# Copy of the repeated bias rows behind the index keys' send, and the second query chunk one choice round sooner, in an eight-core decoder layer

### Which function is being tuned?

```python
h = rms_norm(x, norm_g) * (1.0 + scale[:, None]) + shift[:, None]
(a_q, a_kv, a_gate, a_silu, b_in, b_silu,
 c_q, c_kv, c_iq, c_ik, c_iw, c_silu) = split_columns(h @ w_in)
'a_q': rms_norm(a_q.reshape(B, T, A_HEADS, HEAD_DIM), a_qnorm),
...
dots = jax.nn.relu(jnp.einsum('bthd,bsd->bths', qi, kidx).astype(jnp.float32))
score = jnp.einsum('bth,bths->bts', wi.astype(jnp.float32), dots)
top_v, top_i = lax.top_k(score, n_keep)          # n_keep = 256 for the sample
bias = rel_c[t5_bucket(q_pos[None, :, None] - top_i)]
s = jnp.einsum('bthd,btkd->bthk', q, k_g).astype(jnp.float32) * HEAD_DIM ** -0.5 + bias.transpose(0, 1, 3, 2)
```

### Which lines change?

The copy of line 519 is issued behind the send of the index keys (line 530), which waits until ScalarE has cast the index queries and keys. In VectorE's order the second query chunk's scaling (`queries(1)`) now stands behind one round of the sample's choice and ahead of the other, where it stood behind both. Nothing that is computed differs.

```diff
@@ GpSimd
                 gather(pkeys[:, i * KW:(i + 1) * KW], I["pool_keys"], i, s_keys[i % 2])
             pool.dma_start(kwinS[:, :], I["win_keys"]).then_inc(s_kwin, 16)
-            pool.dma_start(d_rep.rearrange("p (h x) -> p h x", h=12), bass.AP(d_rows.tensor, d_rows.offset + SC0, [[0, NQ], [XL, 12], [1, TXL]])).then_inc(b_rep, 16)
...
             pool.wait_ge(qi_ok, 1)
             pool.dma_start(O["ikT"], ikO[:, :]).then_inc(d_out, 16)
+            pool.dma_start(d_rep.rearrange("p (h x) -> p h x", h=12), bass.AP(d_rows.tensor, d_rows.offset + SC0, [[0, NQ], [XL, 12], [1, TXL]])).then_inc(b_rep, 16)
             for blk in (("kcmp", 0), ("kcmp", 1), ("vcmp", 0)):
                 send_keys(blk)
@@ VectorE
             key_norm(1)
-            sample_top(2)
+            sample_top(1)
             queries(1)
+            sample_top(1)
             key_norm(2)
```

### What does the profiler show before the change?

The page is one execution under the profiler, slowest core; times in us unless marked ns, Lnnn a source line. Parts: engine busy times, 40 slices in busy tenths (PEclk is TensorE's granted clock), DMA queues, the critical chain, the costliest instruction groups (busy, mean ns, idle before and its releaser), DMA issues.

```text
span 686.0 us, 9362 instructions; the slowest of 8 cores (662.3 to 686.0 us)
## 1 busy us (share of the span) xinstructions
PE 631.4 (92%) x3984; PEld 496.9 (72%) x3984; DVE 335.4 (49%) x542; ACT 90.0 (13%) x206; POOL 84.6 (12%) x110
## 2 busy tenths in 40 slices
PE   2198999999955999999989999999999999999998
PEld 0185756776731767688979977976756789989998
DVE  1414423011220132148999899499999576522000
ACT  0014212120000001212110000201120132120000
POOL 5400001222100000000400500010012350000000
PEclk9998999999986999999995699999999689999999
DMA  8899987999999946172954657877998776547880
GB/s 251 281 271 333 307 267 224 304 323 317 319 115 221 330 152 232 56 217 71 252 186 126 187 210 253 300 236 230 342 295 304 242 232 194 185 119 247 289 304 26
DMA packets 45785, 160.37 MB, mean 234 GB/s; under 512 B 6611, under 2 KB 7555, under 8 KB 45123
## 3 DMA queue, kind: packets, MB, share of 16 engines
q1 hardware_dynamic: 38880, 139.79, 63.1%
q0 software_dynamic: 5856, 18.74, 11.3%
q10 hardware_dynamic: 1008, 1.25, 0.6%
HBM read 158.45 MB, written 4.14 MB: 237 GB/s over the span
## 4 chain that ended last, share of the span: by engine, by line
PE 67%; DVE 20%; DMA 9%; POOL 2%; issue 1%; ACT 0%; SPq 0%; DVEq 0%
PE bank L805 15%; PE bank L696 14%; PE bank L1206 8%; DMA ring<-in_stream 8%; PE bank L645 7%; DVE wrk L1744 6%; DVE st L1743 6%; PE bank L785 4%; PE bank L601 4%; PE bank L827 2%; POOL raw L496 2%; DVE wkp L1732 2%; DVE st L1731 2%; PE bank L712 1%; DVE rs L1696 1%
## 5 line engine op out<-in xcount | busy, mean ns | idle before, releaser
L805 PEld LDWEIGHTS bank<-hO,ring 128*128 128x128 f32 x1024 | 135.8, 216 | 10.0 <-issue 9.5
L805 PE MATMUL bank<-hO,ring 128*128 128x68 f32 (+1 forms) x1024 | 137.1, 299 | 2.2 <-DVE zqA L1757 2.2
L785 PE MATMUL bank<-hT,ring 128*128 128x258 f32 x448 | 104.6, 387 | 0.0
L696 PE MATMUL bank<-hT,ring 128*128 128x258 f32 x448 | 104.1, 385 | 0.5 <-DMA ring<-in_stream 0.5
L696 PEld LDWEIGHTS bank<-hT,ring 128*128 128x128 f32 x448 | 83.0, 189 | 23.3 <-issue 9.7
L785 PEld LDWEIGHTS bank<-hT,ring 128*128 128x128 f32 x448 | 84.6, 192 | 18.1 <-issue 5.8
L645 PE MATMUL bank<-xt,ring 128*128 128x256 f32 x256 | 63.5, 406 | 21.6 <-DVE xt L1588 18.3
L645 PEld LDWEIGHTS bank<-xt,ring 128*128 128x128 f32 x256 | 50.9, 203 | 39.7 <-DVE xt L1588 20.1
L601 PE MATMUL bank<-ring,cpad 128*32 128x512 f32 x384 | 58.6, 626 | 18.9 <-DMA ring<-in_stream 18.8
L1743 DVE MAX8 st<-wrk 16x8 f32<-16x2052 f32 x32 | 73.2, 2288 | 1.1
L1744 DVE MATCH_REPLACE8 wrk<-st,wrk 16x2052 f32<-16x2052 f32 x32 | 72.6, 2270 | 0.0
(11 more groups left out here) (352 smaller groups left out, 519.2 us busy)
## 6 DMA issues: line engine op xcount, KB each, us to landing
ring<-in_stream SPq DMA_DIRECT2D x250, 512.0 KB, 6.4
hT<-in_xT SPq DMA_DIRECT2D x4, 1032.0 KB, 20.4
ring<-in_stream SPq DMA_DIRECT2D x5, 426.0 KB, 8.6
bias_repeated<-bias_rows POOLq DMA_DIRECT2D x1, 1728.0 KB, 35.5
ring<-in_stream SPq DMA_DIRECT2D x4, 384.0 KB, 6.8
bias<-bias_repeated POOLq DMA_DIRECT2D x12, 128.0 KB, 8.6
out_win_old<-in_win_rows POOLq DMA_DIRECT2D x1, 1016.0 KB, 8.2
xres<-in_x_own POOLq DMA_DIRECT2D x1, 544.0 KB, 7.3
```

The lines of the kernel that those rows point to most:

```text
L696: last = mm(bank[b0 + f][:, 0:HALF], w[:, c0 + x * P:c0 + (x + 1) * P], hT3[:, 4 * q + x, halves[f]], start=(x == 0), stop=(x == 3))
L785: last = mm(bank[b0 + f][:, 0:HALF], w[:, x * P:(x + 1) * P], hT3[:, k, halves[f]], start=(k == 0), stop=(k == KD - 1))
L805: last = mm(b[:, y * n:(y + 1) * n], w[:, x * 512 + y * P:x * 512 + (y + 1) * P], hO3[:, k, NB - n:NB], start=(k == 0 and y == 0), stop=(k ...
```

### How long did it take before?

| what | value |
|---|---|
| time, three runs | 681.1, 681.51, 699.74 us; median 681.51 us |
| profiled execution, its own time | 687.82 us |
| its span, slowest core (core 6) | 686.0 us (cores 662.3 to 686.0) |
| TensorE busy | 631.4 us, 92% |
| VectorE busy | 335.4 us, 49% |
| copy into the repeated rows: size, issue to landing | 1728 KB, 35.5 us |
| ring tile of 512 KB: median issue to landing | 6.4 us, 250 tiles |
| send of the index keys (line 530) issued at | 267.64 us |
| the 12 bias loads (line 539) issued | 326.2 to 331.8 us |
| one round of the sample's choice, mean | 2.288 + 2.270 us |
| DMA share, 270 to 280 us and 280 to 290 us | 0.24 and 0.12 |
| DMA share, 290 to 300, 300 to 310, 310 to 320 us | 0.69, 0.70, 0.29 |
| granted TensorE clock, 199 to 203, 207 to 211, 211 to 216 us | 1.00, 0.50, 0.50 |

### What did the forecast say?

Around the copy the prediction took the kernel as bound by TensorE and the stream feeding it: 681.5 - 21.9 - 2.0 = 657.6 us, given as 659.5 us for a small loss in the first query chunk, range 651 to 669 us.

### Did it help?

The edit saved 5.1% of the run time.

The changed kernel took 649.56 us (median of four runs, 648.15 to 672.83) beside 684.98 us for the kernel before on the same chip (681.1 to 699.74). The ratio is 0.9494, with an interval of 0.94 to 0.9588. That is faster, and faster than the range of 651 to 669 us that was forecast.

A forecast was written before the change was run, and what follows sets the result against it.

The forecast's parts named there:

- The forecast of 21.9 us for this step: Modulation tiles to the third step behind them: 31.19 us against 9.29 us one period earlier, so moving the copy regains 21.9 us.
- the claim that these us reach the end: All work behind the copy, VectorE's long choice too, is started by TensorE's results, so the full 21.9 us shorten the kernel.
- The small loss that was allowed for in the first query chunk: Copy in its new place: nothing or a few us given back, so 659.5 us was said instead of 657.6 us.
- the term for the second edit: Second query chunk's scaling ends 4.6 us sooner, TensorE's 2.2 us wait for it goes, and 2 us of that hold.
- The rival that was named, the ring running dry in the first query chunk: Moved copy holds ring tiles 31 us, the same 22 us are lost: 683 us; chance of a time within 2%: 0.10.

### Why the forecast had the direction right and the size wrong

The measured outcome has two causes. The larger is the copy. In the kernel before, the copy of 1728 KB between two places in memory ran while TensorE took weight tiles as fast as they came; one tile took 31.15 us to land, and 21.9 us were lost against the same steps one period earlier. Issued behind the index keys' send the copy landed in 24.3 us under a stretch that needs few tiles, and TensorE of the slowest core waited for none. The kernel with this move alone took 661.95 us against 682.9 us before, 21.0 us less. The forecast of 21.9 us for this step was right in its mechanism and near in its size, and so was the claim that these us reach the end. That the two sizes are so close is partly luck, as the interval of this comparison is 6 to 28 us. The small loss that was allowed for in the first query chunk did not come: the ring carried it, also where the copy took 29.1 us and ran on over its first 7 us.

The step that failed is the term for the second edit: the wait of TensorE was read as 2.2 us long, its end as worth 2 us. It was worth 12.4 us beside the moved copy (661.95 to 649.51 us). The wait itself was measured rightly; what was left out is the clock behind it. After 2.2 us of idle TensorE the granted clock went to 0.50 (1.2 GHz), and in the kernel before it stayed there up to about 390 us on the slowest core, through the third query chunk of 68-column matmuls and the start of the next value block. A piece of 80 of these matmuls took 16.97 us on the slowest core and 9.57 us on a core whose clock had come back. The lag then passed to VectorE, which waited 9.0 us for the prompt's compressed keys before it could go on with its long choice of keys, and that choice sets the end of the stage.

That the clock is the cause, and not the order of VectorE's work, is shown by a run. With the copy moved, the scaling left late, and four useless matmuls in the wait, the third chunk began no sooner and the kernel took 651.71 us, which is 10.2 of the 12.4 us. One execution of the kernel with the copy moved alone says the same without any change of code: a core that had the 2.2 us wait but kept the full clock spanned 647.7 us, one that lost it spanned 660.1 us, and 9.9 of these 12.4 us lie between the index rows and the output product.

With the copy left in its old place the second edit gave less, 682.9 to 674.65 us or 8.3 us, and an interval of 0 to 9 us. Its trace shows the full clock behind the chunk all the same, on all eight cores from 352 to 400 us. Whether the edit is worth less there or the scatter of the kernel before hides some of it is open.

Of the 10.3 us that separate the traces of the copy's move alone and of the full change between the index rows and the output product (363.2 and 352.9 us), 9.0 us are there at the compressed keys, as VectorE's wait. Another 1.8 us come behind the first prompt scores, where the kernel with the copy's move alone has a second wait of TensorE, 1.5 us, and where six of its cores show a granted clock of 0.66 to 0.93 from 505 to 530 us. That this rest, and the 2.2 us by which the kernel with the useless matmuls stays above the full change, come from that second wait was not tried.

The range was missed by 1.4 us because of this one term: 681.5 less 21.9 and 12.4 is 647.2 us, and 649.56 us was measured. The profile of before held the sign: the page shows the granted clock at 5 and 6 tenths in the two slices from 360 to 394 us, with TensorE at 9 tenths busy, and the stretch from 360 to 400 us reads 0.63. The forecast used the falling clock for the copy's stall, where it was inside the 21.9 us, and not for the wait that it priced from the list of waits alone. The rival that was named, the ring running dry in the first query chunk, did not occur.

The Trainium skill, page "TensorE: Matmul & The Clock Gate", Part 1, describes a gate that lets pass either half or all of TensorE's pulses, by how busy it has been. The traces agree in the two levels, 0.50 and 1.00, and in that idle time came ahead of each fall that was looked at here. By that rule the wait had to be priced with what follows it. How long the half clock then lasts the traces tell otherwise: from 370 to 380 us the kernel before has TensorE busy 10.00 of 10 us and still at 0.50, and there the measurement decides.

### What carries over to other kernels?

A short wait of TensorE can cost its own length and then the clock behind it, so look at the granted clock of the stretch behind each wait before pricing it; here a wait of 2.2 us was worth 12.4 us with the copy moved. Where a wait can't be removed, matmuls without use in it are a cheap way to find out what the clock is worth, here 10.2 us. And a copy between two places in memory belongs under a stretch where the ring is full and tiles are taken slowly, since here 75 to 128 GB/s passed beside and with it, against 299 and 348 GB/s ahead of it, and for 14 us the ring got nothing.

### What did the runs show of the hardware?

The half clock outlasted the idle time by far, with TensorE never idle again: in the kernel before, three cores were at 0.77 to 0.96 in the mean of 362 to 375 us, and the other five still at 0.50. The first three are the cores of shortest span (662.3, 665.7 and 669.5 us against 675.7 to 686.0). On the slowest core the full clock came back only at about 390 us, 3 us after 258-column matmuls took over from the 68-column ones (line 785 begins at 386.77 us). Whether their width brings it back was not tried.

The same wait of 2.2 us did not lower the clock each time: on seven of eight cores it did in the kernel with the copy moved alone, and on one it did not. A longer wait need not cost more: the changed kernel has one of 7.0 us ahead of 486 us, and its clock, 0.62 in the 6 us behind it, is 1.00 from 492 us on.
